# One program for a two-layer encoder step: DMA transposes, interleaved projections, softmax weights as the stationary operand in layer 1

## What was changed

The barriers and the stack of buffers go: each engine runs one program from start to end, and every SBUF buffer has a fixed address, drawn by hand. Every turn (normed rows, rotated queries and keys, attention output) is a DMA transpose from SBUF to SBUF, all of them issued on SyncE's queue; the caches of layer 1 come turned from the host, and weights and caches come in the layout in which they are read. In layer 0 a head's queries, keys and values are projected together, token tile by token tile, between the attention steps of the head before; in layer 1 a head pair's keys and values are projected between the steps of the one before it. The output projections lie between the last steps of the last head. In layer 1 blocks of 256 queries are used, the softmax weights are the stationary operand, 65 columns (64 values and a one, which gives the sum) move, the bias is added in PSUM, and a step's columns are cut to what the band needs. The norm of a tile follows its residual add. The outputs of the keys of layer 1 leave in turned form and are turned on the host.

```diff
-                    ins = e.transpose(pt[:, kc * 128:(kc + 1) * 128], xn[k % 2][:, kc * 128:(kc + 1) * 128], ident[:])
...
-                                ins = e.transpose(f_turn(tau)[:, i * 128:(i + 1) * 128], K16[tau % 2][:, i * 128:(i + 1) * 128], ident[:])
...
-                                ins = e.transpose(f_turn(tau)[:, at:at + 128], ON[f % 4][:, i, :], ident[:])
...
-                        e.matmul(obank(0)[:, c0:c1], V[:, kb, 0, :], pt[:, 0, c0:c1], start=first, stop=False)
-                        e.matmul(obank(0)[:, c0:c1], V[:, kb, 1, :], pt[:, 1, c0:c1], start=False, stop=final)
-                        e.matmul(obank(1)[:, c0:c1], epat[:, 0, :], pt[:, 0, c0:c1], start=first, stop=False)
-                        e.matmul(obank(1)[:, c0:c1], epat[:, 1, :], pt[:, 1, c0:c1], start=False, stop=final).then_inc(*pv_done.up())
...
-            next_phase()
...
+        h = at("h", H_AT, [128, NT, D], F32)
+        A = at("A", A_AT, [128, 8, NTOK], BF16)
+        B = at("B", B_AT, [128, 8, NTOK], BF16)
...
+            def turn_queries_keys(q):
+                u, t = q // NT, q % NT
+                e.wait_ge(rot_done.sem, rot_done.at(q + 1))
+                if u >= 2:
+                    e.wait_ge(score_done.sem, score_done.at(L0["head_at"][u - 1]))
+                e.dma_start_transpose(out=QKT[u % 2][:, :, t * 128:(t + 1) * 128], in_=QK16[q % 3][:].rearrange("p a d -> p (a d)")).then_inc(*qk_in[q % 3].up())
...
+            def turn_rows(k):
+                p, t = k // NT, PASS_TILES[k // NT][k % NT]
+                e.wait_ge(xn_done.sem, xn_done.at(NT + k + 1))
+                if p == 2:
+                    e.wait_ge(q1_done.sem, q1_done.at(8 * (t // 4 + 1)))
+                e.dma_start_transpose(out=A[:, :, t * 128:(t + 1) * 128], in_=XN[k % 2][:]).then_inc(*xt_in[k % 2].up())
...
+            def block_sums(n):
+                b = L0["blocks"][n]
+                m = 2 if b["j"] < 8 else 1
+                oc, of, s8 = OC[n % 2], OF[n % 2], S8[n % 3]
+                e.wait_ge(pv_done.sem, pv_done.at(b["at"] + 1))
+                e.reciprocal(s8[:, 0:m], PO[:, 0:m, 129]).then_inc(*end_step.up())
+                e.tensor_copy(oc[:, 0:m, :], PO[:, 0:m, 0:130])
+                e.wait_ge(end_step.sem, end_step.at(3 * n + 1))
+                e.scalar_tensor_tensor(s8[:, 0:m], PO[:, 0:m, 128], neglam[:, 0:1], s8[:, 0:m], ALU.mult, ALU.mult).then_inc(*end_step.up())
+                e.tensor_scalar(of[:, 0:m, 128], PO[:, 0:m, 128], RT_EPS, 1.0, ALU.mult, ALU.mult)
+                e.wait_ge(end_step.sem, end_step.at(3 * n + 2))
+                for i in range(m):
+                    ins = e.scalar_tensor_tensor(of[:, i, 0:128], PO[:, i, 130:258], s8[:, i:i + 1], oc[:, i, 0:128], ALU.mult, ALU.add)
+                ins.then_inc(*sums_out.up())
...
+            def bias(g):
+                st = L1["steps"][g]
+                if st["kind"] == "far":
+                    return
+                s, g3 = PS[g % 2], G3[st["u"] % 2][:, :, ::-1]
+                e.wait_ge(score1_done.sem, score1_done.at(g + 1))
+                if g in L1["head_at"]:
+                    e.wait_ge(g3_done.sem, g3_done.at(st["u"] + 1))
+                if st["kind"] == "near":
...
+            def end_block(n):
+                b = L1["blocks"][n]
+                m = 2 if b["j"] < 8 else 1
+                o = PO[:, n % 2, 0:130 * m].rearrange("p (x d) -> p x d", d=65)
+                e.wait_ge(pv1_done.sem, pv1_done.at(b["at"] + 1))
+                e.reciprocal(S1[n % 2][:, 0:2 * m], o[:, :, 64]).then_inc(*inv_done.up())
+                if n >= 3:
+                    e.wait_ge(o1_in[n % 3].sem, o1_in[n % 3].at(n // 3))
+                e.wait_ge(inv_done.sem, inv_done.at(n + 1))
+                e.tensor_tensor(ON1[n % 3][:, 0:m].rearrange("p i a d -> p (i a) d"), o[:, :, 0:64],
+                                S1[n % 2][:, 0:2 * m].unsqueeze(2).broadcast_to([128, 2 * m, 64]), ALU.mult).then_inc(*on1_done.up())
...
+                    ins = e.matmul(PF[:, q % 2, 0:384], A[:, kc, t * 128:(t + 1) * 128], W[u % 2][:, kc, :], start=(kc == 0), stop=(kc == 7))
...
+            for g in range(L0["end"]):
+                if g + 2 < L0["count"]:
+                    scores(g + 2)
+                fill0(g)
+                if g < L0["count"]:
+                    values(g)
...
+                    ins = e.matmul(PF[:, q % 2, 0:n], WK[a % 2][:, kc, :], A[:, kc, c0:c0 + n], start=(kc == 0), stop=(kc == 7))
...
+                    ins = e.matmul(PF[:, q % 2, 0:256], A[:, kc, b * 128:(b + 1) * 128], WV[a % 2][:, kc, :], start=(kc == 0), stop=(kc == 7))
...
+                    ins = e.matmul(PF[:, q % 2, :], B[:, kc, a * 128:(a + 1) * 128], Wo[1][:, kc, b * 512:b * 512 + 512], start=(kc == 0), stop=(kc == 7))
...
+            def scores1(g):
+                st = L1["steps"][g]
+                u, j, s, kt = st["u"], st["j"], PS[g % 2], KT1[st["u"] % 2]
+                if g >= 2:
+                    e.wait_ge(exp1_done.sem, exp1_done.at(g - 1))
...
+                        ins = e.matmul(s[:, a, 0:128], mkl[64 * a:64 * a + 64, 1, :], mkr[64 * a:64 * a + 64, 1, :], start=False, stop=True)
+                else:
+                    far = st["kind"] == "far"
+                    for kb, c0, qts in st["pieces"]:
+                        q0, n = 256 * j + 128 * qts[0], 128 * len(qts)
                         for a in range(2):
+                            ins = e.matmul(s[:, a, c0:c0 + n], kt[64 * a:64 * a + 64, kb * 128:(kb + 1) * 128], B[64 * a:64 * a + 64, u, q0:q0 + n],
+                                           start=True, stop=not far)
+                        if far:
+                            for a in range(2):
+                                ins = e.matmul(s[:, a, c0 + n - 64:c0 + n], mkl[64 * a:64 * a + 64, 2, :], mkr[64 * a:64 * a + 64, 0, 0:64], start=False, stop=True)
+                ins.then_inc(*score1_done.up())
...
+            def values1(g):
+                st = L1["steps"][g]
+                u, n, pt = st["u"], st["n"], PT1[g % 3]
+                o, v = PO[:, n % 2, :], V1[u // 2 % 2][:, u % 2]
...
+                        ins = e.matmul(o[:, a * 65:a * 65 + 65], pt[:, a, 0:128], v[:, 16, a * 65:a * 65 + 65], start=(a == 0), stop=False, skip_group_check=True)
+                else:
+                    opened = not st["first"]
+                    for kb, c0, qts in st["pieces"]:
+                        for x, qt in enumerate(qts):
+                            for a in range(2):
+                                c = (2 * qt + a) * 65
+                                ins = e.matmul(o[:, c:c + 65], pt[:, a, c0 + 128 * x:c0 + 128 * x + 128], v[:, kb, a * 65:a * 65 + 65],
+                                               start=not opened, stop=False, skip_group_check=True)
+                                opened = True
+                ins.then_inc(*pv1_done.up())
...
+        with nc.Block() as block:
+            @block.sync
+            def _(e):
+                sync_program(e)
```

More of the change, by code:

```diff
@@ L23 @@
 EPS = 1e-6
-LEXT = 896
-GW = 768
 NEG = -30000.0
@@ L28 @@
 LAM0 = 0.8 - 0.6 * math.exp(-0.3 * 0)
+RT128 = math.sqrt(128.0)
+RT_EPS = math.sqrt(128.0 * EPS)
 BLOCKS = [(0, 512), (512, 512), (1024, 512), (1536, 512), (2048, 128)]
-KV_ITEMS = [("p", t) for t in range(NT - 1)] + [("s", s) for s in range(4)]
-NKV = len(KV_ITEMS)
-KV_SKEW = 3
+BASE = 16512
+H_AT, A_AT, B_AT = 0, 69632, 104448
+R0_AT, R1_AT, R2_AT, R3_AT, K_AT = 139264, 155648, 175328, 191840, 211136
 class Sig:
@@ L41, in __init__ @@
         self.step = step
-        self.total = 0
-        self.base = 0
     def up(self):
-        self.total += self.step
         return self.sem, self.step
     def at(self, k):
[L50 to L61, removed]
-        else:
[L63 to L76, removed]
@@ L79, in plan_a0 @@
[L79 to L137, removed]
@@ L140, with spread @@
-(A0_STEPS, A0_NS, A0_G, A0_LAST, A0_MARK, A0_TURN_MARK, A0_TURN_STEP, A0_PAIRS, A0_TURN_AT, A0_DONE, A0_TURNS, A0_TURN_OF) = plan_a0()
-A0_NTURN = len(A0_TURN_MARK)
+        return k * self.step
+def spread(steps, need, limit, total, lead, cost, soft):
+    count = len(steps)
+    whole = sum(cost[:soft])
+    mark, w, m = {}, 0.0, lead
+    for g in range(count):
+        w += cost[g]
+        m = max(m, min(total, round(lead + (total - lead) * min(1.0, w / whole))))
+        mark[g] = m
+    for g in range(count - 1, -1, -1):
+        mark[g] = max(mark[g], need.get(g, 0), 0)
+    for g in range(1, count):
+        mark[g] = max(mark[g], mark[g - 1])
+    for g in range(count):
+        mark[g] = min(mark[g], limit.get(g, total))
+    for g in range(count - 2, -1, -1):
+        mark[g] = min(mark[g], mark[g + 1])
+    return mark
@@ new lines, with plan_layer0 @@
+LEAD0 = 8
+SAMPLE0 = [7, 7, 7, 6, 6, 5, 5, 4]
+def plan_layer0():
+    steps, blocks, head_at = [], [], []
+    for u in range(8):
+        head_at.append(len(steps))
+        order = list(range(8))
```

(226 more changed lines are left out.)

2096 lines of the change are left out of this document (922 added, 1174 removed).

## The computation

```python
# per core: 2048 prompt rows + 4 x 32 sample rows (17 tiles of 128), D = 1024
# layer 0: 8 heads of (2 x 64) queries/keys and 128 values
hn = rmsnorm(h, g_attn[0]); q, k, v = split(hn @ w_a_qkv, 3); q, k = rope(q), rope(k)
p = softmax(q1 @ k1.T / 8) - lam * softmax(q2 @ k2.T / 8)    # prompt: block-causal, chunks of 64
o = rmsnorm(p @ v, a_subln) * (1 - lam0); h = h + o @ w_a_o  # samples: 1024 cached keys + 32 new
h = h + square(relu(rmsnorm(h, g_mlp[0]) @ w_ff1[0])) @ w_ff2[0]
# layer 1: 16 heads of 64, one shared K/V
k, v = split(rmsnorm(h, g_kv) @ w_kv, 2); q = rmsnorm(h, g_attn[1]) @ w_b_q
o = softmax(q @ k.T / 8 + rel_bias) @ v   # own chunk + 8 before it; samples: 512 cached + 32 new
h = h + o @ w_b_o
h = h + square(relu(rmsnorm(h, g_mlp[1]) @ w_ff1[1])) @ w_ff2[1]
y = rmsnorm(h, g_final)                   # also returned: k and v of both layers
```

## Where the time went without the edit

| | before |
|---|---|
| measured time, median of 3 | 2866.98 us (2864.99 to 2869.67) |
| span of the profiled execution, slowest core | 2863.6 us |
| cores | 2840.5 to 2863.6 us, mean granted clock 0.883 to 0.893 |
| TensorE matmul busy | 2263.5 us (79%) |
| VectorE / ScalarE / GpSimd busy | 1049.1 / 1077.8 / 704.7 us |
| instructions | 49130 |
| HBM read / written | 171.11 / 39.32 MB |

### Its profile

How to read it: one execution, slowest core, us unless ns; L and a number is a source line. 1 busy time by engine, 2 the same in 40 slices (tenths; PEclk the granted TensorE clock), 3 DMA queues, 4 the chain that set the end, 5 groups by cost and what they waited for, 6 DMA issues and landing times. The chain is left out here.

```text
span 2863.6 us, 49130 instructions; the slowest of 8 cores (2840.5 to 2863.6 us)
## 1 busy us (share of the span) xinstructions
PE 2263.5 (79%) x16576; PEld 1240.0 (43%) x16576; DVE 1049.1 (37%) x2272; ACT 1077.8 (38%) x1903; POOL 704.7 (25%) x1029
## 2 busy tenths in 40 slices
PE   0768788888777999999777666776667579999994
PEld 0435555555534444444443443344424244444442
DVE  0646556666523112112424334433444241111214
ACT  2425455555424121213445454544545242112131
POOL 0132222222202342432012221122111114334230
PEclk9989999998887999999787776877878779999997
DMA  6032333332217820300202313233121233033003
GB/s 175 1 52 45 66 70 70 73 70 62 51 30 104 125 44 16 59 1 1 45 17 32 43 29 34 25 44 43 25 27 29 37 67 60 1 59 60 1 1 132
DMA packets 169041, 137.80 MB, mean 48 GB/s; under 512 B 91088, under 2 KB 136800, under 8 KB 166752
## 3 DMA queue, kind: packets, MB, share of 16 engines
q0 software_dynamic: 108608, 75.81, 19.1%
q1 hardware_dynamic: 60192, 58.86, 8.0%
HBM read 171.11 MB, written 39.32 MB: 73 GB/s over the span
## 5 line engine op out<-in xcount | busy, mean ns | idle before, releaser
L1334 DVE TENSOR_TENSOR h<-pss,h 128x1024 f32<-128x1024 f32 x136 | 166.5, 1224 | 783.0 <-PE pss L1371 783.0
L1301 ACT ACTIVATE RL<-pso 128x512 f32<-128x512 f32 (+1 forms) x320 | 170.3, 533 | 645.1 <-PE pso L1351 629.6
L776 ACT ACTIVATE PT<-pss 128x1024 bf16<-128x1024 f32 (+2 forms) x312 | 299.1, 964 | 273.8 <-PE pss L842 212.8
L792 PE MATMUL pso<-W,A 128*128 128x256 bf16 x1088 | 195.2, 292 | 61.7 <-DVE B L710 35.2
L1351 PE MATMUL pso<-A,W1b 128*128 128x512 bf16 (+1 forms) x1280 | 238.9, 347 | 2.4 <-ACT RL L1301 2.4
L1351 PE MATMUL pso<-A,W1a 128*128 128x512 bf16 (+1 forms) x1280 | 239.5, 348 | 0.0
L1044 ACT ACTIVATE PT<-SB 128x1024 bf16<-128x1024 f32 x224 | 176.6, 803 | 162.2 <-DVE SB L989 138.3
L1281 POOL TENSOR_TENSOR H1a<-RL 128x512 bf16<-128x512 f32 (+1 forms) x160 | 145.6, 910 | 326.7 <-ACT RL L1301 325.1
L1281 POOL TENSOR_TENSOR H1b<-RL 128x512 bf16<-128x512 f32 (+1 forms) x160 | 145.3, 910 | 310.6 <-ACT RL L1301 309.8
L882 PE MATMUL pso<-Vx,PT 128*128 128x129 bf16 x2176 | 189.1, 234 | 13.8 <-DVE OC L721 13.3
L882 PEld LDWEIGHTS pso<-Vx,PT 128*128 128x128 bf16 x2176 | 158.1, 105 | 33.7 <-issue 23.8
(11 more groups left out here) (168 smaller groups left out, 3685.5 us busy)
## 6 DMA issues: line engine op xcount, KB each, us to landing
h<-x SPq DMA_DIRECT2D x17, 512.0 KB, 24.3
y<-ys SPq DMA_DIRECT2D x17, 512.0 KB, 2.7
CV<-cavx POOLq DMA_DIRECT2D x8, 1032.0 KB, 16.1
CK<-cakt POOLq DMA_DIRECT2D x8, 1024.0 KB, 11.0
ak<-KST SPq DMA_DIRECT2D x64, 128.0 KB, 1.9
av<-VST SPq DMA_DIRECT2D x64, 128.0 KB, 1.9
W1a<-w_ff POOLq DMA_DIRECT2D x16, 512.0 KB, 11.4
W2a<-w_ff POOLq DMA_DIRECT2D x16, 512.0 KB, 19.9
```

What stands on the lines that cost most here:

```text
L776: e.activation(out=PT[g % 3][:, :, 0:n], in_=PS_S[g % 2][:, :, 0:n], func=AF.Exp, scale=0.125).then_inc(*exp_done.up())
L792: ins = e.matmul(out, A[:, kc, t * 128:(t + 1) * 128], W[v % 2][:, kc, :].rearrange("p (x d) -> p x d", x=2), start=(kc == 0), stop=(kc == 7))
L1301: e.activation(out=RL[fc % 2][:, 0:n], in_=obank(fc % 4)[:, 0:n], func=AF.Relu).then_inc(*relu_done.up())
L1334: e.tensor_tensor(h[:, t, :], PS_S[t % 2][:].rearrange("p a n -> p (a n)"), h[:, t, :], ALU.add).then_inc(*h_done.up())
```

## Measured

Faster: a run takes 21.8% less time than it did.

The new kernel takes 2239.85 us (median of 4, 2231.93 to 2246.29) against 2866.07 us (median of 4) for the one before: ratio 0.7816, 95% interval 0.7794 to 0.7837, or 626 us less. The span of the profiled execution is 2239.1 us. Some executions of any of these kernels run some per cent longer, with a lower granted clock on one die or both, and all ratios leave these out.

A forecast was written before the change was run, and what follows sets the result against it. The prediction took TensorE to set the time, busy throughout the second MLP but waiting around the MLPs. Terms summed to minus 675 us, or 2,190; with 30 added for handoffs it forecast 2,220 us, range 2,120 to 2,370.

The forecast's parts named there:

- the terms for layer 0: Layer 0: head loop stays near 590 us, minus 10; stretch between loop and MLP shrinks, minus 100 for both layers.
- the start: Start of layer 0: attention begins near 60 us where the first score matmul started at 208.7 us, minus 150.
- the 30 us added for handoffs: Whole kernel: 30 us added to the summed forecast for handoffs that the new order doesn't hide.
- 350 for the loop: Layer 1 heads: 310 us of TensorE work at full clock, 410 us with chained score buffers, from some 760: minus 350.
- half of 100 for its end: Between loop and MLP: about 125 us each become 60 us of output projection plus edges, minus 100 for both layers.
- a longer VectorE chain that holds the accumulator: Layer 0 head loop: accumulator held longer, so despite turns leaving, the loop stays near 590 us, minus 10.
- The stretch between first MLP and layer 1: Between MLP and layer-1 heads: some 110 us become the 60 us query projection, minus 50.
- The tail: End of the kernel: gives 15 us.
- The rival: All turns through one DMA queue: small ones over 5 us in order would end the kernel near 2,950 us; slower 0.02.

## Afterwards

### Why the prediction was right, and where it missed

**Direction and size held.** Forecast were 2,220 us in a range of 2,120 to 2,370; measured were 2239.85 us, from 2866.07. The change that was forecast, 646 us, was 626. That it is so close is in part luck: the terms for layer 0 and for the start were 65 and 20 us too good, and the 30 us added for handoffs and terms that came out 34 us better than forecast made up for most of it.

**Main cause.** Layer 1, from its first key projection to the first MLP matmul, fell from 846 to 436 us, 410 of the 625 us between the two traces; forecast were 350 for the loop and half of 100 for its end, and measured were 373 and 38. The forecast set 310 us of TensorE work and 100 us of waits for the new loop; the trace has 284 us busy and 93 us of waits. So the size was right. As reasons the forecast named the four 512-column matmuls per step that become 65-column ones, turns that leave TensorE, projections that fill its waits, and dropped blocks. The first of these, as the main reason, was wrong. With the values stationary and the softmax weights moving again in the new kernel it took 48 us more; with most value matmuls left out of the old kernel it took 18 us less, though 54 us of columns at full clock were gone (the granted clock of that loop also fell, from 0.77 to 0.71).

What made the old stage long, as far as the runs show it, was the order: each head ran three stretches one after another, key/value projections (23 us), prompt steps (45 us) and samples (21 us), and TensorE waited within each. The largest single piece is the samples: with only the samples of layer 1 taken out, the old kernel took 2691.74 us, 177 us less: TensorE was busy 78 us less in the loop and waited 102 us less, at a granted clock of 0.86 in place of 0.77. Some 150 us of that can be gain, as the new kernel still spends some 28 us on them (an estimate: two of the 23 steps of a head, which takes 40 us). They cost so much because they were a chain of cache load, turn, copy, scores, bias and exp for two streams at a time, with the load of the next two waiting for the first two's values. The forecast did not name this chain. With the new kernel's projections put into one lump per head it took 50 us more, and by the trace this is clock and not waits: TensorE waited 111 us in the stage against 115, and the granted clock of the loop was 0.72 against 0.90. The three differences, 177, 50 and 48 us, were measured in different kernels and overlap somewhat; together they explain at most 275 of the 410 us.

**What of layer 1 stays open.** Some 135 us or more are not tried alone. What the traces have for them: the first value matmul of a block waited 55 us in all for ScalarE's read of the sums in the old kernel; key turns had to return before a head's first score; masked blocks of scores are gone; and the end of the stage, where output projection, norm and turns took 96 us as a phase, takes 58 us after the last value matmul now. Part of it is clock: the granted clock of the loop was 0.77 and is 0.90. In the loop TensorE's busy time fell from 512 to 284 us and its waits from 238 to 93, and no run separates work that is gone, clock and order for the whole.

**The start.** Forecast was first attention near 60 us, a gain of 150; it came at 78.7 us, a gain of 130. The mechanism was right and the term too large: the first turn of a tile, a DMA transpose, was issued at 14.5 us and its first matmul came at 45.5 us, while x and the weights were loading (198 GB/s over the first 78.7 us).

```profile
14.52 39.63 SPq L479 DMA_TRANSPOSE A<-xa  x4
...
45.50 2.72 PE L1192 MATMUL pf<-wqkv,A 128*128 128x384 bf16 x8 [45.50 <-DMA A<-xa]
```

**Layer 0 was the step that failed outright.** Forecast were 10 us less for the head loop and 50 less for its end; both together took 5 us more (700.7 against 695.8). Three things were missed. First, the end was put at 125 us, up to the first matmul with the MLP's second weights (932.6 us); the MLP begins at 904.5, and the stretch was 96 us long, so some 30 of the 50 us were never there. Second, the output projection laid between the last head's steps was expected to hide. With it moved behind the loop in both layers the kernel took 14 us less, not more; layer 0 was as long (617 us of loop and 83 us behind it), and layer 1 was shorter by some 17 us. Third, the loop's waits were put to a longer VectorE chain that holds the accumulator, with no price of its own and none for the DMA queues: 590 us were forecast for the loop, 617 measured. With the cache loads of heads 1 to 7 cut to a small part the kernel took 45 us less. A cache load of 2 MB begins at each head's end, while stores of new keys and values are under way; a store can then take up to 16.2 us to land where the median is 2.6, and the stores' ring has three buffers. VectorE waits for a buffer (50.6 us in ten waits), and behind that wait, in its program, stands the work that frees the accumulator. Two stores that were issued right behind such loads (168.95 and 244.96 us), with their start and their time to landing, and what VectorE does meanwhile behind the first:

```profile
169.11 16.18 DMA akv<-kv
245.06 15.56 DMA akv<-kv
```

```profile
178.74 0.42 DVE L860 TENSOR_TENSOR ts<-pf,cs 128x256 f32<-128x256 f32 x1
185.38 0.29 DVE L865 COPY kv<-pf 128x128 f32<-128x128 f32 x1 [6.22 <-DMA akv<-kv]
185.59 0.16 DVE L873 RECIPROCAL s<-po 128x2 f32<-128x2 f32 x1
```

TensorE's wait for the accumulator was 13 us in the old loop, 81 us in the new one, and 50 us with the loads cut. So the longer VectorE chain may well cost something too; how much was not tried alone.

The Trainium skill, "DMA: Bandwidth & Descriptors", section "Issuing engines are not separate DMA queues", says that transfers started by different engines run on the same 16 DMA engines and interleave. By that a store from SyncE's queue can suffer from a cache load from GpSimd's, and the traces agree: with the loads cut, VectorE's waits for the stores fall to 5.2 us.

**The smaller terms.** The stretch between first MLP and layer 1 was put at 110 us and forecast to become 60; the query projection took 57.1 us where it had taken 96.3, and the MLP stage before it fell by 24 us, as norm and turns now go on behind the last MLP matmuls. That is 63 us of gain where 50 were forecast. The tail was to give 15 us and, with the second MLP, gave 26. The 30 us added for handoffs were needed, but in layer 0, whose sum was 65 us too good.

**The rival.** It held that a small DMA transpose of over 5 us in order would make the kernel slower. It counted 208 small ones; the trace has 280, as the attention output of both layers is turned too. The 136 of the first head loop (128 x 256) landed after 2.4 us in the median, the 144 of the attention output after 2.9 us, and the 85 of 128 x 1024 after 3.1 to 3.3 us, under the pace of the projections, which is one tile in some 4 us. So one queue was enough, except where a large load ran beside it.

### What to carry to other kernels

Before pricing the matmuls of a stage, divide the time of one head into its stretches and ask for each what else could run there: a small side job (here four streams of 32 rows) that is a serial chain of its own can cost more than the heaviest matmuls. What it is worth to lay work between steps differs: 50 us for the projections of layer 1, and by the trace through the clock; nothing or less for the output projections. When a change moves work about, compare the granted clock of the stage before putting the difference to waits. A store whose buffer an in-order engine waits for should not share its moment with a 2 MB load (here 45 us of 2240); look at the longest landing, not at the median.

### What the runs showed of the hardware

- A DMA transpose from SBUF to SBUF of 128 x 256 bf16 in the first head loop keeps SyncE's queue for 1.2 us and lands after 2.4 us (medians of 136); one of 128 x 1024 keeps it as long (1.23 us) and lands after 3.1 us (68). While x and the first weights were loading the issue took up to 24 us and the landing up to 34.9 us.
- The granted clock of layer 1's loop was 0.77 in the old kernel, 0.86 without the samples' stretches, and 0.71 with most value matmuls left out. In the new kernel it was 0.90, with the projections in lumps 0.72, and with the softmax weights moving 0.96. With the lumps, 10 us of attention steps alone had a granted clock of 0.50, the lower of its two levels (1.2 GHz), with TensorE busy 8.2 of them; the lump behind them had 0.91. How much of each measured difference is clock and how much is wait was not separated, except that with the lumps the waits did not grow.
